# Second chunk's high products inside the first chunk's loop, sums ahead of a split, one split moved, and a new beginning, in a two-layer decoder step

**Profile.** The page is one execution under the profiler, slowest core; times in us unless marked ns, Lnnn a source line. Parts: engine busy times, 40 slices in busy tenths (PEclk is TensorE's granted clock), DMA queues, the critical chain, the costliest instruction groups (busy, mean ns, idle before and its releaser), DMA issues. The chain is left out here.

```text
span 1281.5 us, 22724 instructions
## 1 busy us (share of the span) xinstructions
PE 1175.6 (92%) x8549; PEld 1084.7 (85%) x8549; DVE 766.5 (60%) x1043; ACT 586.7 (46%) x946; POOL 249.1 (19%) x475
## 2 busy tenths in 40 slices
PE   6999998998999999799999776799998988999998
PEld 4999997797999999799998333599996788999997
DVE  3585843447888833776555575446635368788534
ACT  5447532455666544523345221154614465666443
POOL 5001001110755520000000111001003104755400
PEclk9999999998999999899999787799998989999999
DMA  9738554743455355444444888747638534544351
GB/s 214 241 125 284 198 185 140 300 145 119 144 164 164 115 169 189 164 140 157 143 152 136 295 311 295 278 165 274 219 132 308 164 100 149 178 165 135 124 161 58
DMA packets 177592, 233.72 MB, mean 182 GB/s; under 512 B 5406, under 2 KB 153258, under 8 KB 177520
## 3 DMA queue, kind: packets, MB, share of 16 engines
q1 hardware_dynamic: 159760, 170.27, 41.3%
q0 software_dynamic: 17760, 62.42, 13.6%
HBM read 207.50 MB, written 25.16 MB: 182 GB/s over the span
## 5 line engine op out<-in xcount | busy, mean ns | idle before, releaser
L329 DVE TENSOR_TENSOR wl<-raw,wh 128x2048 fp32r<-128x2048 f32 (+2 forms) x154 | 332.3, 2158 | 304.2 <-ACT wh L326 304.1
L412 PE MATMUL ps<-hh,wh 128*128 128x288 f32 x1504 | 451.1, 300 | 16.8 <-DVE wl L329 7.2
L412 PE MATMUL ps<-hl,wh 128*128 128x288 f32 x1504 | 446.2, 297 | 0.0
L412 PE MATMUL ps<-hh,wl 128*128 128x288 f32 x1504 | 444.7, 296 | 0.0
L326 ACT ACTIVATE wh<-raw 128x2048 fp32r<-128x2048 f32 (+3 forms) x154 | 277.6, 1803 | 275.9 <-PE ps L412 254.1
L412 PEld LDWEIGHTS ps<-hh,wh 128*128 128x128 f32 x1504 | 284.2, 189 | 20.7 <-issue 16.9
L412 PEld LDWEIGHTS ps<-hh,wl 128*128 128x128 f32 x1504 | 285.6, 190 | 0.0
L412 PEld LDWEIGHTS ps<-hl,wh 128*128 128x128 f32 x1504 | 284.7, 189 | 0.3
L412 PE MATMUL ps<-aH,wh 128*128 128x288 f32 x352 | 104.5, 297 | 0.0
L412 PE MATMUL ps<-aL,wh 128*128 128x288 f32 x352 | 103.9, 295 | 0.0
L412 PE MATMUL ps<-aH,wl 128*128 128x288 f32 x352 | 103.7, 295 | 0.0
(11 more groups left out here) (310 smaller groups left out, 1707.4 us busy)
## 6 DMA issues: line engine op xcount, KB each, us to landing
raw<-w_ffn_up SPq DMA_DIRECT2D x44, 1024.0 KB, 5.1
raw<-w_in_odd SPq DMA_DIRECT2D x24, 1024.0 KB, 5.2
ring<-cache_mem_k POOLq DMA_DIRECT2D x16, 1024.0 KB, 7.4
raw<-state_retention SPq DMA_DIRECT2D x16, 1024.0 KB, 6.6
out<-raw POOLq DMA_DIRECT2D x16, 1024.0 KB, 7.1
raw<-w_ffn_down SPq DMA_DIRECT2D x16, 768.0 KB, 4.8
raw<-w_in_even SPq DMA_DIRECT2D x10, 1024.0 KB, 6.9
raw<-w_ffn_down SPq DMA_DIRECT2D x16, 640.0 KB, 4.4
```

The source lines that it names most:

```text
L329: e.tensor_tensor(wl[:, c % 2, 0:kn, :], src, wh[:, c % 2, 0:kn, :].bitcast(F32), ALU.subtract).then_inc(lo_ready, 1)
L412: mm = pe.matmul(out, lhsT, rhs, start=(kc == 0 and n_k == 0 and n == 0), stop=(kc == g.nk - 1 and n_k == kn - 1 and n == 2))
```

**Starting point.**

- median of three runs: 1284.28 us (1279.71 to 1287.39)
- the profiled execution: 1283.89 us, its span 1281.5 us
- TensorE busy (PE): 1175.6 us, 92%
- VectorE (DVE): 766.5 us, 60%
- ScalarE (ACT): 586.7 us, 46%
- GpSimd (POOL): 249.1 us, 19%
- granted TensorE clock, mean: 0.965

**Reference program.**

```python
def trunk(x, ...):
    for l in range(2):
        x = x + rms_norm(mixer_l(rms_norm(x, norm_mix_pre[l])), norm_mix_post[l])
        x = x + rms_norm(cross_attn(l, rms_norm(x, norm_x_pre[l]), mk, mv), norm_x_post[l])
        x = x + rms_norm(ffn(l, rms_norm(x, norm_ffn_pre[l]), prev), norm_ffn_post[l])

def ffn(l, h, prev):
    up = h @ w_ffn_up[l]                          # 1024 -> 5632
    up, new = causal_dwconv(up, prev, conv_ffn[l])  # three taps
    gt, val = jnp.split(up, [2816], axis=-1)
    return (gelu(gt) * val) @ w_ffn_down[l], new
```

**Modification.** There are four parts.

In `first_step` the high by high products of the second chunk (16 matmuls) stand inside the loop over the tiles of `hh` of the first chunk, which so waits for the `wh` of the second chunk too; `gained_high` squares tiles 0 and 1 after `hh` 1 and tiles 2 and 3 after `hh` 3, no longer all at the end.

In `add_branch` for the up projections and the input of layer 1, the VectorE split of the stage's third chunk (`early`) comes behind the sums of squares, where it stood ahead of them.

In the up projection, the splits of chunk 4 (the first chunk of step 2) are made in step 0, on ScalarE before its Gelu and on VectorE after its second pair of outputs; they were made in step 1. Step 1 leaves the loop.

GpSimd's clear of `pB` stands five cache loads later and doesn't wait for `sc_ps`. At the beginning, ScalarE's queue issues the loads of the gains, and SyncE's queue goes from x to the weights; GpSimd's loads wait for x; only the first gains are transposed first; `hh` and `hl` are made straight from the transposed x in PSUM, and the copies to `xT` are shared by ScalarE and VectorE; the split of the first chunk comes after four tiles; the rest of the gains and the taps are transposed after the first chunk's products.

```diff
@@ gained_high
                 act.activation(hh[:, t, :], xT[:, t, :], ACT.Copy, scale=gain(t)).then_inc(h_hi, 1)
+                if with_squares and t in (1, 3):
+                    squares(act, t - 1, t + 1)
             if with_squares:
-                squares(act)
+                squares(act, 4)
@@ add_branch
             sums(dve, 2 * q + 2, 2)
+            if last:
+                last()
@@ first_step
                             pe.matmul(ps[:, FIRST_BANKS[half] + j, 0:T], w[:, (c + half) % 2, k, cut], pairs(k)[0],
                                       start=w is wh and k == 0, stop=False)
+                    if half == 0:
+                        for j in range(2):
+                            pe.matmul(ps[:, FIRST_BANKS[1] + j, 0:T], wh[:, (c + 1) % 2, k, j * P:(j + 1) * P], pairs(k)[0],
+                                      start=k == 0, stop=False)
...
             pe.wait_ge(lo_ready, g.first + 1 + CREDIT)
+            pe.wait_ge(hi_ready, g.first + 2)
             high(0, (wh, wl))
             low(0)
-            pe.wait_ge(hi_ready, g.first + 2)
-            high(1, (wh,))
@@ act_even
+            act.wait_ge(s("const_ps"), 2)
+            act.activation(gT[:, 2 * DT:P], ps[:, 7, 2 * DT:P], ACT.Copy)
+            act.activation(cwT[:, 0:2 * P + 8], ps[:, 6, 0:2 * P + 8], ACT.Copy).then_inc(s("gT_ready"), 1)
@@ pe_even
-            first_step(pe, g, 3 * l, normed, s("in_even"), CREDIT)
+            def sum_and_taps(i, idx):
+                if idx == 0:
+                    ssq(pe, 0)
...
+                    transpose(pe, ps[:, 7, 0:P], rowsn[:])
+                    for r in range(3):
+                        n = P if r < 2 else 8
+                        tr = transpose(pe, ps[:, 6, r * P:r * P + n], cwn[0:n, r, :], n)
+                    tr.then_inc(s("const_ps"), 1)
@@ SyncE
-            for n, name in enumerate(GAINS):
-                sp.dma_start(rowsn[2 * DT * n:2 * DT * (n + 1), :], a[name].rearrange("l (t p) -> (l t) p", p=P)).then_inc(s("gain_in"), 16)
...
@@ GpSimd
+            pool.wait_ge(s("x_in"), 64)
             cf = a["conv_ffn"].rearrange("l j (t p) -> (l j t) p", p=P)
...
-                    if n == 4:
-                        pool.wait_ge(s("sc_ps"), 4 * l + 4)
-                        pool.memset(pB[:], 0.0).then_inc(s("own_zero"), 1)
                 for n in range(DEC_B + 4, 2 * DEC_B):
                     pool.wait_ge(s("kTb_ps"), 32 * l + 4 * (n - 7))
                     cache(n)
+                    if n == DEC_B + 5:
+                        pool.memset(pB[:], 0.0).then_inc(s("own_zero"), 1)
@@ ScalarE
+            for n, name in enumerate(GAINS):
+                act.dma_start(rowsn[2 * DT * n:2 * DT * (n + 1), :], a[name].rearrange("l (t p) -> (l t) p", p=P))                     .then_inc(s("gain_in" if n else "x_in"), 16)
...
             for t in range(DT):
                 act.wait_ge(s("xt_ps"), t + 1)
-                act.activation(xT[:, t, :], ps[:, t % 4, 0:T], ACT.Copy).then_inc(x_ready, 1)
...
+                if t % 2 == 0:
+                    act.activation(xT[:, t, :], ps[:, t % 4, 0:T], ACT.Copy)
+                act.activation(hh[:, t, :], ps[:, t % 4, 0:T], ACT.Copy, scale=gcol("pre", 0)(t)).then_inc(h_hi, 1)
+                if t == 3:
+                    split(act, order[0], 0, 0, True)
...
@@ ScalarE, up projection
                     last_tap(i, 0)
+                    if first:
+                        split(act, *target(gu, 1, 0, False), True)
...
                 step(0, first=True)
-                with act.Fori(1, gu.steps - 1) as i:
+                step(1, second=True)
+                with act.Fori(2, gu.steps - 1) as i:
@@ VectorE, beginning
+                        if t == 4:
+                            split(dve, order[0], 0, 0, False)
+                        dve.wait_ge(h_hi, t + 1)
+                        if t % 2:
+                            dve.tensor_copy(xT[:, t, :], ps[:, t % 4, 0:T])
+                        dve.scalar_tensor_tensor(out=hl[:, t, :], in0=ps[:, t % 4, 0:T], scalar=gcol("pre", 0)(t),
+                                                 in1=hh[:, t, :].bitcast(F32), op0=ALU.mult, op1=ALU.subtract).then_inc(h_lo, 1)
...
@@ VectorE, branches and up projection
-                add_branch(dve, q + 1, lambda: (held(dve, G["o", l], False), early(dve, G["up", l], False, 0)))
+                add_branch(dve, q + 1, lambda: held(dve, G["o", l], False),
+                           last=lambda: early(dve, G["up", l], False, 0))
...
-                        if not first:
+                        if not first and not (second and half == 0):
                             split(dve, *target(gu, i, half, last), False)
+                        if first and half == 1:
+                            split(dve, *target(gu, 1, 0, False), False)
@@ TensorE, beginning
-            pe.wait_ge(s("x_in"), 48)
+            pe.wait_ge(s("x_in"), 64)
+            transpose(pe, ps[:, 5, 0:2 * DT], rowsn[0:2 * DT, :], 2 * DT).then_inc(s("const_ps"), 1)
...
                 if l == 0:
-                    pe.wait_ge(x_ready, 8)
+                    pe.wait_ge(h_lo, 6)
```

More of the change, by code:

```diff
@@ L476, in gained_high, with squares @@
                 act.activation(hh[:, t, :], xT[:, t, :], ACT.Copy, scale=gain(t)).then_inc(h_hi, 1)
+                if with_squares and t in (1, 3):
+                    squares(act, t - 1, t + 1)
             if with_squares:
-                squares(act)
-        def squares(act):
-            for t in range(DT):
+                squares(act, 4)
+        def squares(act, t0=0, t1=DT):
+            for t in range(t0, t1):
                 act.activation(sq[:, t, :], xT[:, t, :], ACT.Square).then_inc(sq_ready, 1)
@@ L487, in gained_low, with add_branch @@
                                      in1=hh[:, t, :].bitcast(F32), op0=ALU.mult, op1=ALU.subtract).then_inc(h_lo, 1)
-        def add_branch(dve, q, after, middle=None, before=None):
+        def add_branch(dve, q, after, middle=None, before=None, last=None):
             invert(dve, 2 * q + 1)
@@ L1172, in pe_even @@
             g = G["in", l]
-            first_step(pe, g, 3 * l, normed, s("in_even"), CREDIT)
+            def sum_and_taps(i, idx):
+                if idx == 0:
+                    ssq(pe, 0)
+                    pe.wait_ge(s("gain_in"), 16 * (len(GAINS) + 1))
+                    pe.wait_ge(s("taps_in"), 48)
+                    transpose(pe, ps[:, 7, 0:P], rowsn[:])
[3 more added lines that the diff above has]
+                    tr.then_inc(s("const_ps"), 1)
+            products(pe, g, normed, s("in_even"), CREDIT, i0=0, i1=1, need=lambda k: pe.wait_ge(h_lo, k + 1),
+                     hook=sum_and_taps)
             products(pe, g, normed, s("in_even"), CREDIT, i0=1, i1=2)
@@ L1435, in _ @@
             sp.dma_start(xn[0:NS, 2, :], a["x_sample"].rearrange("b t d -> (b t) d")).then_inc(s("x_in"), 16)
-            for n, name in enumerate(GAINS):
-                sp.dma_start(rowsn[2 * DT * n:2 * DT * (n + 1), :], a[name].rearrange("l (t p) -> (l t) p", p=P)).then_inc(s("gain_in"), 16)
-            rows = 2 * DT * len(GAINS)
-            sp.dma_start(rowsn[rows:rows + 4, :], a["sgu_vnorm"][0].rearrange("(t p) -> t p", p=P)).then_inc(s("gain_in"), 16)
-            sp.dma_start(rowsn[rows + 4:rows + 16, :], a["conv_short"][0].rearrange("j (t p) -> (j t) p", p=P)).then_inc(s("gain_in"), 16)
             sp.sem_inc(landed[0], 16)
@@ L1599, in _ @@
         def _(act):
+            for n, name in enumerate(GAINS):
+                act.dma_start(rowsn[2 * DT * n:2 * DT * (n + 1), :], a[name].rearrange("l (t p) -> (l t) p", p=P))                     .then_inc(s("gain_in" if n else "x_in"), 16)
+            rows = 2 * DT * len(GAINS)
+            act.dma_start(rowsn[rows:rows + 4, :], a["sgu_vnorm"][0].rearrange("(t p) -> t p", p=P)).then_inc(s("gain_in"), 16)
+            act.dma_start(rowsn[rows + 4:rows + 16, :], a["conv_short"][0].rearrange("j (t p) -> (j t) p", p=P)).then_inc(s("gain_in"), 16)
+            act.wait_ge(s("set_up"), 2)
+            act.activation(small[:, 7:8], eps_col, ACT.Sqrt)
+            act.wait_ge(s("const_ps"), 1)
+            act.activation(gT[:, 0:2 * DT], ps[:, 5, 0:2 * DT], ACT.Copy).then_inc(s("gT_ready"), 1)
+            act.wait_ge(s("gT_ready"), 1)
             for t in range(DT):
                 act.wait_ge(s("xt_ps"), t + 1)
-                act.activation(xT[:, t, :], ps[:, t % 4, 0:T], ACT.Copy).then_inc(x_ready, 1)
[L1604 to L1611, removed]
+                if t % 2 == 0:
[3 more added lines that the diff above has]
+                    split(act, order[0], 0, 0, True)
             split(act, order[0], 0, 1, True)
             for t in range(DT):
+                act.wait_ge(h_lo, t + 1)
                 act.activation(sq[:, t, :], xT[:, t, :], ACT.Square).then_inc(sq_ready, 1)
@@ L1707, in last_tap, with step @@
                                        scale=ftap(l, 2, i * 2 + FT * half + j)).then_inc(s("conv_in"), 1)
```

(24 more changed lines are left out.)

**Predicted.** TensorE, busy for 92% of the span with unchanged work, was taken as the bound, so only idle time could be won. 2.5 + 4.1 + 1.7 + 1.4, about 9.7 us, gave 1274.5 us; range 1267 to 1282 us.

**Effect.** The kernel now needs 1.3% less time.

| | before | after |
|---|---|---|
| median | 1281.99 us (1278.94 to 1287.39) | 1267.12 us (1260.89 to 1272.49) |
| ratio after / before | | 0.9869, 95% interval 0.983 to 0.9908 |
| profiled execution, its span | 1283.89 us, 1281.5 us | 1272.49 us, 1270.8 us |
| TensorE busy | 1175.6 us | 1169.2 us |
| granted TensorE clock, mean | 0.965 | 0.971 |

The kernel is 1.3% faster, about 16.8 us by the ratio (1282 x 0.0131) and 14.9 us by the two medians; 9.7 us were forecast. TensorE's busy time fell by 6.4 us although it executes the same products, and its granted clock was 0.971 to 0.976 in the four executions of after, against 0.965 to 0.969 in 58 executions of the kernel before, timed beside the experiments. That is the first sign that idle time alone doesn't account for the gain.

The account below looks back on a forecast made before the run.

Parts of the forecast that it names:

- four places: TensorE idle time won at the beginning (2.5 us), chunk 4 (4.1 us), the sums (1.7 us) and the high products (1.4 us).
- the term for the clear: GpSimd's moved clear of pB: frees GpSimd for cache loads that nothing shown waits for, 0 to 1 us, not summed.
- The second failed step: Whole kernel: TensorE's amount of work stays the same, so only its idle stretches at the places touched can be won.
- The heads of stages: Three heads of stages: sums ahead of the split win 1.7 us, second chunk's high products win 1.4 us.
- The two gaps at each head: Each of three heads: 0.6 us from the sums behind the split, 0.5 us between tiles of hh, both won.
- the high products and the sums: Three heads: high products fill gaps between tiles of hh, 1.4 us; sums ahead of the split, 1.7 us; counted separately.
- I expect all 4.1 us back: Up projections: waits of 2.4 and 1.7 us for chunk 4's low part vanish because its split comes a step earlier.
- The rival named in the forecast: Up projection: the wait for chunk 4 returns at chunk 5; 3 to 4 us left, 1281 us; within 0.5% 0.26.
- The beginning: Start: first product at about 17.5 us, 3 us won, 0.5 us lost to transposes of gains and taps; 2.5 us summed.
- two terms were too small: The clear, 0 to 1 us and not summed, and the heads of stages, 3.1 us in all.
- two too large: Chunk 4's split in the up projections, 4.1 us, and the beginning, 2.5 us.
- its worst case: Up projection: chunk 4's split ahead of the Gelu delays step 0's convolution and outputs, 1286 us; slower 0.04.

**Why the prediction had the direction right and the size too small.**

The forecast was 9.7 us, all of it idle time of TensorE at four places; the measured ratio is 0.9869, about 16.8 us. The main cause of the gain is that TensorE comes to the attentions and to the heads of stages with shorter waits, and that in the attentions the clock falls less often behind them: moving GpSimd's clear of `pB` alone gave a ratio of 0.9966 (4.4 us), and the changes at the heads alone (the second chunk's high products earlier, the sums ahead of a split) 0.9958 (5.4 us), three quarters of what the parts give one by one (13.4 us).

The failed step is the term for the clear, counted as "0 to 1 us" and with nothing in the sum, because "the moved clear of pB frees GpSimd for cache loads that nothing shown waits for". That was the wrong path: the cost was on VectorE, not in GpSimd's queue. While the clear ran (1.88 us), a VectorE operation on 2 elements per partition took 2.25 us instead of 0.35 us, and through ScalarE's exponential and the copy behind it TensorE's wait in layer 0's attention was 3.73 us instead of 1.83 us. With the clear alone moved, the two attentions got 2.3 and 4.2 us shorter from trace to trace. A second clear behind the first cost nothing (ratio 1.0005), since VectorE was waiting for TensorE there.

The second failed step is that all terms were idle time: "the amount of its work stays the same, so only its idle stretches at the places touched can be won". The work stays the same, but not its time. The attentions show it: the same 965 matmuls kept TensorE busy 1.3 and 2.6 us less with the clear alone moved, beside 1.1 and 1.6 us less of idle time. A product starts every 0.24 us at the lower level (1.2 GHz) and every 0.13 us at the upper (2.4 GHz), and with the clear at its old place the fall came towards the end of idle stretches of 3.7 us (layer 0) and 4.1 us (layer 1). The Trainium skill ("TensorE: Matmul & The Clock Gate", section "What's actually happening") says that the chip gates the array's clock by how busy it has recently been; the trace agrees, with a granted clock of 0.72 and 0.64 over 6 us around these two waits, and 1.00 over the whole attention with the clear alone moved. All twelve traced attentions with the clear at its old place were granted less than 1.00 (0.97 to 0.99), and one of the four with it moved. That one is in the whole change: layer 0's attention had the short wait and still a stretch at the lower level, and won 1.7 us against the trace of before, all of it idle time.

The heads of stages were mis-sized too, at 3.1 us for three. The two gaps at each head, forecast as 1.1 us, measured 1.05 us, but the head as a whole won 1.8 us. The rest is busy time, 16.0 us instead of 16.7 us for the same 102 matmuls. Part of it is that a gap of 0.46 us in the record put the next product off by 0.66 us, and part is the clock; the share of each isn't settled, and in the kernel after the lower level lasted as long in the heads as before. The forecast also listed the high products and the sums as two gains that add up. They don't: with the high products in the first loop alone, the sums stayed behind a split whose buffer came free later, TensorE waited 2.71 us for them instead of 0.6 us, the heads grew to 23.9 us, and the kernel was no faster (ratio 1.0004).

"I expect all 4.1 us back" from chunk 4 was too much: with that split alone moved, the ratio was 0.9983 (0.9965 to 1.0), 2.2 us. The wait of 2.4 us was replaced by 0.9 us for the outputs of step 1 and 1.4 us for chunk 5. The rival named in the forecast, that the wait comes back one chunk later, is what the trace shows. What the split's new place does win is the clock: behind one long wait the granted clock fell to 0.93 over 24 us in eight of ten places, and behind the two shorter ones in none of four; the stages concerned got 1.5 us shorter from trace to trace.

The beginning was sized well by the trace: the first product was forecast at 17.5 us and came at 17.76 us with that part alone and 18.53 us in the whole, where x arrived later. By the time, 2.5 us were forecast and 1.4 us measured, in an interval (0.9972 to 1.0007) that holds both 2.5 us and nothing.

So two terms were too small, by 4.4 and 2.3 us, and two too large, by 1.9 and 1.1 us. That the forecast is as near as it is owes something to errors that cancel; what is left between the parts (13.4 us) and the whole (16.8 us) has no term at all and may be noise.

The forecast gave a slower time for the split ahead of the Gelu as its worst case; it did not come, neither with that split alone moved nor in the whole.

**What to carry to other kernels.**

Before costing a GpSimd operation at nothing because GpSimd is idle, look at the durations of VectorE operations beside it: one that is several times its usual length and ends with GpSimd's is being held up, and moving GpSimd's work to where VectorE waits for something else can be free, as the second clear was here (ratio 1.0005). Removing or dividing a wait of TensorE can be worth more than the idle time where the granted clock falls behind it, so look at TensorE's busy time over the same matmuls, or count the matmuls of equal windows, with and without the fall, and in more than one trace. When work is moved forward into a gap, look up which buffer it keeps longer and what stands in a queue behind the refill of that buffer.

**What the hardware did that was not expected.**

Beside the clear of 1.88 us (128x2112 f32), VectorE's TENSOR_SCALAR on 128x2 took 2.25 us instead of 0.35 us and its COPY from PSUM 2.17 us instead of 0.69 us. It happens the other way round too. In the kernel with chunk 4's split moved, the split meets a small GpSimd copy (timeline of that kernel):

```profile
320.98 0.20 POOL L1559 COPY tlS<-zb 128x16 f32<-128x16 f32 x1 [2.54 <-DVE zb L1826]
...
321.20 2.28 DVE L329 TENSOR_TENSOR wl<-raw,wh 128x2048 fp32r<-128x2048 f32 x1
321.34 2.19 POOL L1559 COPY tlS<-zb 128x16 f32<-128x16 f32 x1
```

The same copy takes 0.20 us and then, beside VectorE's 2.28 us, 2.19 us. The two end together, as in the first case, so one waits for the other and doesn't merely run more slowly. The Trainium skill ("SBUF — State Buffer", section "Who interferes with whom") gives this rule: VectorE and GpSimd have one pair of ports in common. A VectorE copy or tensor_scalar can use it in a two-port mode, and VectorE with two SBUF inputs contends for it with a GpSimd operation that reads; the engine that issues first has it for its whole instruction, and the other is blocked. By the durations the trace agrees for the TENSOR_SCALAR and for this split. Which mode the VectorE operations were in no row shows, and the COPY from PSUM stands behind the TENSOR_SCALAR in VectorE's queue, so it may have waited only for that. Who came first can't be read from the recorded starts: in layer 0 the held operation starts 0.34 us before the clear (214.59 and 214.93 us), in layer 1 0.71 us before it, and both times it ends with the clear.

The time at which the full clock comes back wasn't the same at each head: in one execution of the kernel before, the products of layer 0's up projection ran at 0.24 us apart for 6.2 us after the first, and those of layer 1 for 4.1 us, after the same wait of 4.3 us. The clock had fallen earlier in layer 1, when TensorE was still idle. Windows from 1 to 3 us behind the root, layer 0 and layer 1:

```profile
290.59:292.59 2.00, 0.00 (x0) 0.00 (x0) 1.94 (x2) 1.30 (x1) 0.00 (x0) 1.00 0.39 127
1043.45:1045.45 2.00, 0.00 (x0) 0.00 (x0) 1.94 (x2) 1.30 (x1) 0.00 (x0) 0.69 0.40 137
```

The two heads took 22.39 and 21.56 us. So one head in one trace may differ by 0.8 us for no reason of the code; the 1.8 us above are an average over six and twelve heads.
